# Six of the seven products of a dense feed-forward unit, each matmul issued as two halves of 64 stationary columns

**Profile.** One profiled execution on the slowest core, in us unless ns is written; L12 is line 12 of the kernel. 1 busy time (PEld: TensorE's weight loads), 2 busy tenths in 40 slices (PEclk: granted clock), 3 DMA queues, 4 the chain that ended last, 5 costly groups with the idle time before them and its releaser, 6 DMA issues.

```text
span 2240.2 us, 49264 instructions
## 1 busy us (share of the span) xinstructions
PE 2196.3 (98%) x21732; PEld 1621.0 (72%) x21732; DVE 1013.5 (45%) x1926; ACT 488.2 (22%) x956; POOL 26.2 (1%) x66
## 2 busy tenths in 40 slices
PE   8999999999999999999999999999999999999999
PEld 6688757878668886577777778777777885546655
DVE  5755672777664665231121211211204443656763
ACT  3343321111125433120000000000001342223433
POOL 2000000000000000000000000000000000000000
PEclk9999999999999999999999999999999999999999
DMA  9553256587633333549999999999995322443340
GB/s 389 199 214 134 95 196 248 204 326 304 242 132 132 132 113 102 218 172 377 389 399 408 402 401 404 399 396 401 401 419 201 118 109 94 164 152 135 114 151 20
DMA packets 75531, 538.03 MB, mean 240 GB/s; under 512 B 8552, under 2 KB 8560, under 8 KB 11440
## 3 DMA queue, kind: packets, MB, share of 16 engines
q1 hardware_dynamic: 72864, 526.14, 60.4%
q0 software_dynamic: 1360, 4.85, 0.6%
q10 hardware_dynamic: 1088, 3.81, 0.4%
HBM read 529.91 MB, written 4.85 MB: 239 GB/s over the span
## 4 chain that ended last, share of the span: by engine, by line
PE 95%; DVE 3%; ACT 2%; issue 1%; DMA 0%; DVEq 0%; SPq 0%; ACTq 0%
PE ps L979 21%; PE ps L1130 12%; PE ps L492 8%; PE ps L1003 7%; PE ps L503 7%; PE ps L536 6%; PE ps L913 6%; PE ps L1011 4%; PE ps L802 4%; PE ps L930 3%; PE ps L1254 3%; PE ps L827 2%; PE ps L580 2%; PE ps L1152 2%; PE ps L1390 1%; PE ps L1177 1%
## 5 line engine op out<-in xcount | busy, mean ns | idle before, releaser
L979 PEld LDWEIGHTS ps<-hT,ring 128*64 128x64 f32 x11264 | 474.5, 138 | 44.2 <-issue 40.3
L979 PE MATMUL ps<-hT,ring 128*64 128x96 f32 x11264 | 484.3, 247 | 5.1 <-DVEq L2863 3.8
L2061 DVE TENSOR_TENSOR RA<-ps,RA 128x192 f32<-128x192 f32 (+3 forms) x138 | 52.5, 380 | 602.0 <-PE ps L979 540.5
L1618 ACT ACTIVATE RA<-ps 128x192 f32<-128x192 f32 (+4 forms) x195 | 77.3, 397 | 1051.1 <-PE ps L979 579.4
L492 PE MATMUL ps<-ring,hT 128*128 128x256 f32 x896 | 199.0, 381 | 0.0
L492 PEld LDWEIGHTS ps<-ring,hT 128*128 128x128 f32 x896 | 168.3, 190 | 23.9 <-issue 1.5
L1003 PE MATMUL ps<-ring,RA 128*64 128x512 f32 x704 | 167.4, 594 | 0.1
L503 PE MATMUL ps<-hT,ring 128*128 128x256 f32 (+1 forms) x768 | 157.9, 363 | 0.1
L536 PE MATMUL ps<-ring,hT 128*128 128x256 f32 x640 | 147.2, 382 | 2.0 <-DVE hT L2061 1.7
L503 PEld LDWEIGHTS ps<-hT,ring 128*128 128x128 f32 x768 | 135.1, 190 | 18.0 <-issue 0.7
L536 PEld LDWEIGHTS ps<-ring,hT 128*128 128x128 f32 x640 | 119.0, 192 | 19.1 <-issue 2.2
(11 more groups left out here) (370 smaller groups left out, 2569.4 us busy)
## 6 DMA issues: line engine op xcount, KB each, us to landing
ring<-stream SPq DMA_DIRECT2D x497, 1024.0 KB, 8.7
slots_scratch<-YT ACTq DMA_DIRECT2D x7, 384.0 KB, 8.4
x_rows<-x SPq DMA_DIRECT2D x2, 512.0 KB, 12.3
gates_row<-bgate SPq DMA_DIRECT2D x1, 1024.0 KB, 17.1
QT<-bgate SPq DMA_DIRECT2D x1, 1024.0 KB, 19.6
rows_scratch<-RB ACTq DMA_DIRECT2D x2, 512.0 KB, 5.2
out<-x_rows SPq DMA_DIRECT2D x2, 512.0 KB, 2.6
rowt<-rows SPq DMA_DIRECT2D x1, 460.0 KB, 14.6
```

Source lines behind the costliest of these rows:

```text
L979: m = pe.matmul(ps[64 * j:64 * (j + 1), b, c * CAP:(c + 1) * CAP], ring[:, s, k * UC + c * P + 64 * j:k * UC + c * P + 64 * (j + 1)], hT[: ...
L1618: return nc.scalar.activation(out, in_, func, **kw)
L2061: link(v.tensor_tensor(out, a, b, op), c)
```

**Timings so far.**

| | before |
|---|---|
| time, median of 3 runs | 2243.85 us (2241.29 to 2244.57) |
| profiled execution | 2241.95 us |
| span of its trace | 2240.2 us |
| TensorE busy | 2196.3 us (98%) |
| weight load busy | 1621.0 us (72%) |
| VectorE busy | 1013.5 us (45%) |
| ScalarE busy | 488.2 us (22%) |
| granted TensorE clock, mean | 0.995 |

**Task.**

```python
def _swiglu(h, w1, w3, w2):
    return (jax.nn.silu(h @ w1) * (h @ w3)) @ w2
```

**Change tried.**

`column_product` issues each matmul of the products 0, 1, 2, 3, 4 and 6 as two: the lower 64 stationary columns into PSUM partitions 0 to 63 and the upper 64 into partitions 64 to 127, each against the same 128 moving columns. Product 5 stays as it was. A list of two matmuls goes to `finish`, which lets each of the two signal the engine that takes the bank, and counts both.

```diff
                 for k in range(KH):
                     rhs = (S_OF["ffn"][side[i]][:, k, :] if i in side else
                            hT[:, k + KH * (i > 0), (i == 6) * P:(i == 6) * P + P])
-                    m = pe.matmul(ps[:, b, 0:P], w[:, k, :], rhs, start=k == 0 and i in (0, 1, 3),
-                                  stop=k == KH - 1, skip_group_check=i not in (0, 1, 3))
+                    flags = dict(start=k == 0 and i in (0, 1, 3), stop=k == KH - 1, skip_group_check=i not in (0, 1, 3))
+                    if i == 5:
+                        m = pe.matmul(ps[:, b, 0:P], w[:, k, :], rhs, **flags)
+                    else:
+                        m = [pe.matmul(ps[64 * j:64 * j + 64, b, 0:P], w[:, k, 64 * j:64 * j + 64], rhs, **flags)
+                             for j in range(2)]
```

**Forecast.** The prediction took TensorE to bound the stage. A gain of 4.8 us from 960 pairs at 5 ns each, less 0.2 us for switches, gave 2239.2 us, range 2235.5 to 2243.0.

**After the run.** Run time stayed within half a per cent, up by 0.18%.

| | before | after |
|---|---|---|
| time, median of 14 runs each | 2243.02 us (2241.04 to 2244.57) | 2247.03 us (2245.52 to 2250.25) |
| span of the trace | 2240.2 us | 2243.6 us |
| TensorE busy | 2196.3 us | 2200.2 us |
| records on TensorE | 21732 | 22692 |

The ratio of the times is 1.0018, 95% interval 1.0010 to 1.0025: slower by 4.0 us. The forecast was 2239.2 us with a range of 2235.5 to 2243.0.

A forecast was written before the change was run, and what follows sets the result against it.

The forecast's parts named there:

- the price of the switches: Dense feed-forward stage: 0.2 us taken off the gain for switches between halves and the whole product.
- a row of four small halves with 128 columns: Four halves took 0.39 us, some 0.28 us for one, so the second pair starts about 107 ns after the first.
- the size of the gain: Six split products of the dense stage: 960 records become pairs, from 111.7 to about 107 ns, 4.8 us saved.
- 24 half records with 96 columns: Experts: 1.16 us less about 0.25 us, read as 40 ns a half, 80 ns a pair, three quarters of 107.
- TensorE bounds the stage: Dense feed-forward: waits run from seven products, 12.74 us, into the down product, 6.87 us; product gains reach the end almost whole.
- the rival of the forecast: Split products: halves run one behind the other, 960 x 102 ns added, about 2342 us; chance of slower 0.07.
- about 108 ns for a whole matmul with 96 columns: Full stationary side, 96 columns: 3.8 us for 32 records, about 108 ns each once each burst's drain is off.
- the weight load sets it: Whole matmuls with 128 columns: some 5 ns a record beyond the columns' 107 ns, put down to the weight load.
- the second signal of each product: End of each split product: VectorE gets two signals in place of one and keeps slack; no cost was charged.

**Why the prediction was wrong.**

**The cause.** The kernel became 4.0 us slower (2243.02 to 2247.03 us; ratio 1.0018, 1.0010 to 1.0025), because TensorE now changes twice in each of ten units from halves of 64 stationary columns to whole matmuls of 128 and back: around product 5, the one of the seven that was left whole, and around the down product. Each round trip costs about 0.35 us by the starts of the matmuls, 0.20 us into the whole ones and 0.144 us back; the first weight load behind each passage starts together with its matmul, not beside the one before. That is 6.8 us in the stage; the halves give back 2.4 us. With these passages gone, all eight products of a unit in halves, the kernel took 2239.53 us, below the kernel before (ratio 0.9986, 0.9977 to 0.9995); with only product 5 in halves, ten round trips for next to no gain, it took 2246.99 us (1.0019, 1.0010 to 1.0028).

**The step that failed: the price of the switches.** The forecast allowed 0.2 us in all for going between halves and the whole product, without a row for it, and forgot that the down product, 128 stationary columns as well, is a second place of switching. The term is 6.8 us. Much of it could have been read from the kernel before, where small halves of 64 columns (L603) or whole matmuls (L597) lie between the two parts of a down product. Timeline of TensorE before:

```profile
457.14 3.60 PE L930 MATMUL ps<-ring,RA 128*128 128x512 f32 x8
460.58 1.88 PE L597 MATMUL ps<-QT,ones 128*128 128x512 f32 x4
462.29 3.60 PE L930 MATMUL ps<-ring,RA 128*128 128x512 f32 x8
465.73 3.73 PE L913 MATMUL ps<-hT,ring 128*128 128x128 f32 x32
...
478.23 3.60 PE L930 MATMUL ps<-ring,RA 128*128 128x512 f32 x8
481.76 1.10 PE L603 MATMUL ps<-ones,part_sum 128*64 128x1 f32 x32
482.79 3.70 PE L930 MATMUL ps<-ring,RA 128*128 128x512 f32 x8
486.33 3.73 PE L913 MATMUL ps<-hT,ring 128*128 128x128 f32 x32
```

The same eight down records take 460.58 - 457.14 = 3.44 us up to whole matmuls and 481.76 - 478.23 = 3.53 us up to halves; behind them it is 465.73 - 462.29 = 3.44 us against 486.33 - 482.79 = 3.54 us. These are 0.09 and 0.10 us of the two passages, 0.19 of the 0.35 us, without a single run of the change. The forecast had also read a row of four small halves with 128 columns, at 1757.12 us: the whole matmul behind them starts at 1757.44 us, 0.32 us later, where two pairs need 0.22 us.

Not every other shape costs this. In the same kernel a stationary side of 66 columns stands between whole ones of 128 (timeline of TensorE before):

```profile
1772.73 0.59 PE L536 MATMUL ps<-ring,hT 128*128 128x256 f32 x2
1773.16 0.60 PE L580 MATMUL ps<-ident,ring 128*66 128x128 f32 x4
1773.59 1.89 PE L536 MATMUL ps<-ring,hT 128*128 128x256 f32 x8
1775.42 0.32 PE L1203 MATMUL ps<-ring,RA 128*64 128x128 f32 x1
```

The two whole records ahead of the 66 columns take 0.43 us up to them, 0.216 us each as inside a run, and the four of 66 columns 0.43 us, some 0.11 us each: nothing is lost. The eight whole ones ahead of 64 columns take 1.83 us where 8 x 0.216 us is 1.73 us: the 0.09 us (0.093 us from start to start) are there again.

**The second step: the size of the gain.** The forecast put a pair of halves at the 107 ns that its columns need, from 24 half records with 96 columns in 1.16 us that it read as 80 ns a pair, and so 5 ns below the 111.7 ns of a whole matmul. The trace after has 109.2 ns a pair, so 2.5 ns, and 2.4 us in place of 4.8 us. There were two slips. Halves start two by two, so 24 of them hold eleven distances from pair to pair: 1.16 us less 0.25 us for the last one to end, divided by eleven, is 82.7 ns (the starts stand 82.5 ns apart), not 80. And the 107 ns are a quarter of a record of 512 columns, and so hold a quarter of what does not grow with the columns. Pairs of halves start 429.2 ns apart with 512 columns and 109.2 ns with 128: that makes an estimated 0.833 ns a column and 2.5 ns a pair besides, and with 96 columns 82.5 ns, as measured.

**What held.** TensorE bounds the stage: the chain of waits through a unit is TensorE alone before and after, and in the five other kernels the stage moved with the account of TensorE's passages and pairs to some 0.1 us. The halves do run side by side, a pair every 109.2 ns; had they run one behind the other, the rival of the forecast, the kernel would have taken about 2342 us. Whole matmuls of 128 columns do run slower than their columns ask for, and pairs less so. The forecast read about 108 ns for a whole matmul with 96 columns; past the first the starts stand 111.7 ns apart, just as with 128 columns, so the moving columns do not set that pace. That the weight load sets it fits this, and no run isolates it. And the second signal of each product is hidden: with two signals from whole matmuls the kernel took 2243.54 us (1.0002, 0.9993 to 1.0011). The Trainium skill, page "TensorE: Matmul & The Clock Gate", section "The cost: per-tile semaphore tail", gives 26.3 ns for each further signal at the end of a group of tiles. By that the change's 120 further signals would be an estimated 3.2 us if they held TensorE up; here the next product streams meanwhile, and the stage was 209.30 us with and without them.

What stays open: how the 0.35 us divides into emptying the array and loading it. The rows show when the loads and matmuls start, not what the array does between them.

**What to carry to other kernels.**

Count the places where neighbours on TensorE differ in the width of the stationary side before counting what a better shape saves: here a change between 64 and 128 stationary columns and back was worth the gain of some 140 pairs (0.346 us by 2.5 ns), and one between 66 and 128 cost nothing. The longest run of halves in the change had 80 pairs, so it could not pay; of the kernels run here, only the one with all large products of the stage in halves gained. A price for such a passage is often already in the trace, wherever a small product of another shape lies between two large ones: compare the distance from start to start with the same group beside a neighbour of its own shape.

**What the runs showed of the hardware.**

Where a whole matmul of 128 stationary columns followed halves of 64, its weights were not loaded ahead: the load started 0.21 us after the last pair of halves had started, together with its own matmul, and that first whole matmul lasted 0.377 us instead of 0.275 us (with 512 columns 0.697 us instead of 0.592 us). Between 66 and 128 stationary columns no such loss showed. Within a run of halves of 64 stationary columns pairs start 82.5 ns apart with 96 columns, 109.2 ns with 128 and 429.2 ns with 512, so 2.5 ns beyond an estimated 0.833 ns a column; whole matmuls start 111.7 ns apart with 96 columns and with 128. The granted clock in the stage was 1.00, the level of 2.4 GHz, in all six traces, so none of this is the clock.
